# Gate/up groups of a SwiGLU with both gated halves on VectorE, small loads on GpSimd's queue, later casts

### Which function is being tuned?

```
for l in range(4):                              # x: 2048 x 1024 per core
    proj = x @ w_in[l]                          # xa, gb, gc (384 each), p (256), u, v (384 each)
    ya = gb * conv3(gc * xa);  yb = pool(p);  yc = u * (w_spatial @ norm(v) + b)   # u, v after gelu
    h = layer_norm(ALPHA * x + concat(ya, yb, yc) @ w_o[l])
    g, u = h @ w_gate_up[l]                     # 2816 columns each
    x = layer_norm(ALPHA * h + (silu(g) * u) @ w_down[l])
```

### Which lines change?

In a gate/up group the fourth result sum and the second product go from GpSimd to DVE; the silu of the second half no longer waits for that sum and writes to PSUM. DVE makes the weight sums in the middle of a group; in a slab of ten the first one comes one group later than before. Small parameters go from SyncE's queue to GpSimd's, so that SyncE issues x with three small loads after the fourth tile. In layer 0 casts, transposes and evictions of the next block's tiles stand later in the block. In later layers one eviction stands ahead of the block's first gelu.

```
             def copy_w(g):
                 e.wait_ge(m_fv2, g + 1)
+                if g >= 2:
+                    e.wait_ge(v_o2, g - 2 + 1)
...
             def silu_2(g):
-                e.wait_ge(g_c22, g + 1)
-                e.activation(out=FV[g % 2], in_=FV[g % 2], func=AF.Silu).then_inc(a_g2, 1)
+                e.wait_ge(v_c12, g + 1)
+                e.activation(out=PS[where[("fy", g)]][:], in_=FV[g % 2], func=AF.Silu).then_inc(a_g2, 1)
...
                 for n in range(NG):
                     first = l == 0 and n < NG - 1
+                    if n == 0 and l > 0:
+                        evict(xtile(l - 1, 1, 10))
...
+            def sum_22(g):
+                e.wait_ge(v_t22, g + 1)
+                e.wait_ge(v_c12, g + 1)
+                e.tensor_tensor(out=FW[g % 2], in0=FV[g % 2], in1=PS[where[("fu", g)]][:], op=ALU.subtract).then_inc(v_c22, 1)
...
+            def product_2(l, h, m):
+                g = group(l, h, m)
+                e.wait_ge(a_g2, g + 1)
+                e.wait_ge(v_c22, g + 1)
+                e.tensor_tensor(out=ACT_[:, m - 12 if m >= 12 else m, 512:1024], in0=PS[where[("fy", g)]][:], in1=FW[g % 2], op=ALU.mult).then_inc(v_o2, 1)
...
                     conv_taps(l, n, 0)
-                    if l == 0 and n == 0:
-                        spatial_weights(0)
+                    if first:
+                        cast_in(4 * n + 4)
                     conv_z(l, n, 1)
                     conv_out(l, n, 0)
                     if first:
-                        cast_in(4 * n + 6)
+                        cast_in(4 * n + 5)
...
                             sum_21(g)
                             sum_12(g)
-                            if m0 < m < m0 + nm - 2:
-                                weight_sums_1(l, h, m + 2)
+                            late = m0 + 1 if s == 1 else m0 - 1
+                            if m != late - 1 and m < m0 + nm - 2:
+                                weight_sums_1(l, h, m + 2 if m != late else m + 1)
                             if m > m0:
                                 product_1(l, h, m - 1)
+                                product_2(l, h, m - 1)
                             sum_11(g)
+                            if m != late - 1 and m < m0 + nm - 2:
+                                weight_sums_2(l, h, m + 2 if m != late else m + 1)
                             part_22(g)
-                            if m == m0:
+                            sum_22(g)
+                            if m == late:
                                 weight_sums_1(l, h, m + 2)
-                            if m < m0 + nm - 2:
                                 weight_sums_2(l, h, m + 2)
...
-            def gated(l, h, m):
...
+            column_params(0)
             value_weights(0)
             loads_to(8)
+            e.dma_start(out=maskT[:], in_=c_maskT_d).then_inc(d_mask, 16)
+            spatial_params(0)
...
                 if i == 3:
-                    e.dma_start(out=maskT[:], in_=c_maskT_d).then_inc(d_const, 16)
                     e.dma_start(out=PINV[:], in_=c_pinv_d).then_inc(d_const, 16)
...
-                    mixer_params(0)
```

More of the change, by code:

```diff
@@ L171, in build_program @@
         d_x = [sem(f"d_x{i}") for i in range(NT)]
-        d_id, d_const, d_par, d_wsp, d_gb, d_wp, d_out = (sem(n) for n in ("d_id", "d_const", "d_par", "d_wsp", "d_gb", "d_wp", "d_out"))
+        d_id, d_const, d_par, d_bt, d_mask, d_wsp, d_gb, d_wp, d_out = (sem(n) for n in ("d_id", "d_const", "d_par", "d_bt", "d_mask", "d_wsp", "d_gb", "d_wp", "d_out"))
         d_w = [sem(f"d_w{r}") for r in range(SLOTS)]
@@ L183, in build_program @@
         (v_id, v_cast0, v_sum, v_mean, v_m2, v_var, v_vn, v_pch, v_pd, v_z, v_y, v_conv, v_sga, v_sg, v_wmt, v_res, v_nm, v_ve, v_gam, v_beta,
-         v_wsum, v_bsum, v_c21, v_c12, v_c11, v_t22, v_wread, v_bread, v_o1) = (
+         v_wsum, v_bsum, v_c21, v_c12, v_c11, v_t22, v_wread, v_bread, v_o1, v_o2, v_c22) = (
             sem(n) for n in ("v_id", "v_cast0", "v_sum", "v_mean", "v_m2", "v_var", "v_vn", "v_pch", "v_pd", "v_z", "v_y", "v_conv", "v_sga", "v_sg",
-                             "v_wmt", "v_res", "v_nm", "v_ve", "v_gam", "v_beta", "v_wsum", "v_bsum", "v_c21", "v_c12", "v_c11", "v_t22", "v_wread", "v_bread", "v_o1"))
-        g_init, g_veps, g_vpow, g_vsub, g_halo, g_keep, g_padd, g_lpow, g_c22, g_o2 = (
-            sem(n) for n in ("g_init", "g_veps", "g_vpow", "g_vsub", "g_halo", "g_keep", "g_padd", "g_lpow", "g_c22", "g_o2"))
+                             "v_wmt", "v_res", "v_nm", "v_ve", "v_gam", "v_beta", "v_wsum", "v_bsum", "v_c21", "v_c12", "v_c11", "v_t22", "v_wread", "v_bread", "v_o1", "v_o2", "v_c22"))
+        g_init, g_veps, g_vpow, g_vsub, g_halo, g_keep, g_padd, g_lpow = (
+            sem(n) for n in ("g_init", "g_veps", "g_vpow", "g_vsub", "g_halo", "g_keep", "g_padd", "g_lpow"))
         where = {}
@@ L327, in plain_blocks @@
                     e.wait_ge(a_xt, xtile(l, 0, 8 * h + 7) + 1)
-                ou = bank(("fu", g), v_t22, g + 1)
+                ou = bank(("fu", g), v_c22, g + 1)
                 product(ou, s[:, 1], lambda k: XT[:, k, c0:c0 + 512], True, m_fu)
@@ L343, in summed_blocks @@
                 product(ox, w[:, 3], lambda k: XT[:, 4 + k, c0:c0 + 512], True, m_fx)
-                oy = bank(("fy", g), v_c12, g + 1)
+                oy = bank(("fy", g), v_o2, g + 1)
                 product(oy, w[:, 0], lambda k: XT[:, k, c0 + 512:c0 + 1024], True, m_fy)
@@ L372, in down @@
                     if i == 4:
-                        e.wait_ge(g_o2, group(l, h, m0 + nk - 1) + 1)
+                        e.wait_ge(v_o2, group(l, h, m0 + nk - 1) + 1)
                     for nh in range(2):
@@ L393, in tensor_program @@
                     chunk(l, n, "p", 1, m_p, a_p, pair(l, n, 1) + 1)
-                    if first:
-                        transposes(4 * n + 4)
                     if l > 0 and n < 3:
@@ L403, in tensor_program @@
                             pool_out(l, n, j)
-                        if first:
-                            transposes(4 * n + 5 + j)
+                        if first and j > 0:
+                            transposes(4 * n + 3 + j)
                         if l > 0 and n == 2 and j == 0:
@@ L409, in tensor_program @@
                         chunk(l, n, "u", j, m_u, a_u, triple(l, n, j) + 1)
+                        if first and j < 2:
+                            transposes(4 * n + 6 + j)
                         spatial(l, n, j)
@@ L501, in copy_v @@
                 if g >= 2:
-                    e.wait_ge(g_o2, g - 2 + 1)
+                    e.wait_ge(v_c22, g - 2 + 1)
                 e.activation(out=FV[g % 2], in_=PS[where[("fv", g)]][:], func=AF.Copy).then_inc(a_fv, 1)
@@ L529, in scalar_program @@
                         if n == 0:
-                            evict(xtile(l - 1, 1, 10))
                             squares(l - 1, 1, 15)
@@ L535, in scalar_program @@
                             cast(l - 1, 1, 15)
-                    if first:
-                        evict(4 * n + 4)
                     for j in range(3):
@@ L540, in scalar_program @@
                         if n == 0 and j == 0:
-                            e.wait_ge(d_par, 144 * (l + 1))
+                            e.wait_ge(d_par, 48 * (l + 1))
                         conv_tap(l, n, j)
@@ L544, in scalar_program @@
                             pool_out(l, n, j)
-                        if first:
-                            evict(4 * n + 5 + j)
+                        if first and j > 0:
+                            evict(4 * n + 3 + j)
                         if l > 0 and n == 2 and j == 0:
@@ L550, in scalar_program @@
                         gate_gelu(l, n, j)
+                        if first and j < 2:
+                            evict(4 * n + 6 + j)
                     if n < 2 and l > 0:
@@ L571, in scalar_program @@
                                 silu_1(g - 1)
-                                silu_2(g - 1)
                             copy_w(g)
+                            silu_2(g)
                         silu_1(g)
-                        silu_2(g)
                         if s == 0:
@@ L676, in spatial_weights @@
                 e.wait_ge(d_wsp, 32 * (l + 1))
+                e.wait_ge(d_mask, 16)
                 if l > 0:
@@ L770, in part_22 @@
                 e.wait_ge(v_c11, g + 1)
-                e.tensor_tensor(out=FW[g % 2], in0=FW[g % 2], in1=PS[where[("fu", g)]][:], op=ALU.add).then_inc(v_t22, 1)
+                e.tensor_tensor(out=PS[where[("fu", g)]][:], in0=FW[g % 2], in1=PS[where[("fu", g)]][:], op=ALU.add).then_inc(v_t22, 1)
+            def sum_22(g):
+                e.wait_ge(v_t22, g + 1)
+                e.wait_ge(v_c12, g + 1)
+                e.tensor_tensor(out=FW[g % 2], in0=FV[g % 2], in1=PS[where[("fu", g)]][:], op=ALU.subtract).then_inc(v_c22, 1)
             def product_1(l, h, m):
@@ L794, in vector_program @@
```

(60 more changed lines are left out.)

### Where does the old version spend its time?

The page is one execution under the profiler, slowest core; times in us unless marked ns, Lnnn a source line. Parts: engine busy times, 40 slices in busy tenths (PEclk is TensorE's granted clock), DMA queues, the critical chain, the costliest instruction groups (busy, mean ns, idle before and its releaser), DMA issues.

```text
span 2607.3 us, 42407 instructions; the slowest of 8 cores (2581.3 to 2607.3 us)
## 1 busy us (share of the span) xinstructions
PE 2484.6 (95%) x12512; PEld 1155.0 (44%) x12512; DVE 2024.8 (78%) x3417; ACT 1088.8 (42%) x1728; POOL 975.0 (37%) x1185
## 2 busy tenths in 40 slices
PE   4889999999999999999999999999999999999998
PEld 2344444444444444444444444444444444444443
DVE  3668877778787886787878888768777888777887
ACT  2335434344443543443444353434344454343323
POOL 3241524343444251442534334335144424243432
PEclk8999999999999999999999999999999999999999
DMA  9003627445323164452630334536352034374552
GB/s 216 18 6 53 100 54 124 74 73 90 56 54 57 18 113 75 81 91 48 118 65 17 58 66 75 97 52 117 64 97 41 17 57 82 49 124 79 105 129 83
DMA packets 59438, 195.19 MB, mean 75 GB/s; under 512 B 9808, under 2 KB 12624, under 8 KB 59216
## 3 DMA queue, kind: packets, MB, share of 16 engines
q0 software_dynamic: 46784, 164.78, 36.7%
q1 hardware_dynamic: 12432, 27.71, 3.6%
HBM read 348.83 MB, written 8.39 MB: 137 GB/s over the span
## 4 chain that ended last, share of the span: by engine, by line
PE 80%; DVE 8%; issue 5%; DMA 3%; ACT 1%; SPq 1%; DVEq 0%; POOL 0%; POOLq 0%; ACTq 0%
PE P L317 37%; PE P L361 23%; PE P L275 9%; PE P L312 7%; DMA W<-w_gu_t 2%; PE P L251 2%; DVE SM L598 1%; PE P L265 1%; DMA X<-x 1%; DVE VW L744 1%; DVE SM L603 1%; PE P L295 1%; DVE SM L601 1%; DVE VW L743 1%; DVE X L687 1%
## 5 line engine op out<-in xcount | busy, mean ns | idle before, releaser
L361 PE MATMUL P<-W,BIG 128*128 128x512 bf16 x2816 | 617.1, 379 | 0.0
L275 PE MATMUL P<-XT,W 128*128 128x512 bf16 x1792 | 418.1, 389 | 12.4 <-ACT XT L434 7.6
L361 PEld LDWEIGHTS P<-W,BIG 128*128 128x128 bf16 x2816 | 273.8, 98 | 322.6
L687 DVE SCALAR_TENSOR_TENSOR X<-X,P 128x512 f32<-128x512 f32 x384 | 258.2, 684 | 168.9 <-PE P L361 142.9
L317 PE MATMUL P<-TR,W 128*128 128x512 bf16 x1408 | 338.7, 384 | 29.0 <-DVE VR L756 29.0
L317 PE MATMUL P<-XT,VW 128*128 128x512 bf16 x1408 | 332.8, 380 | 0.3 <-DVE BIG L776 0.3
L317 PE MATMUL P<-XT,W 128*128 128x512 bf16 x1408 | 332.6, 379 | 0.3 <-DVE XT L730 0.3
L275 PEld LDWEIGHTS P<-XT,W 128*128 128x128 bf16 x1792 | 174.5, 100 | 223.9 <-issue 36.3
L479 ACT ACTIVATE SQ<-X,MV 128x1024 bf16<-128x1024 f32 x128 | 147.0, 1148 | 283.9 <-DVE MV L695 283.9
L497 ACT ACTIVATE VR<-P 128x512 f32<-128x512 f32 x176 | 104.8, 596 | 378.1 <-PE P L317 308.2
L982 POOL TENSOR_TENSOR MV<-MV,CNH 128x1 f32<-128x1 f32 x128 | 75.6, 591 | 447.1 <-DVE MV L701 447.1
(11 more groups left out here) (85 smaller groups left out, 3485.3 us busy)
## 6 DMA issues: line engine op xcount, KB each, us to landing
W<-w_gu_t POOLq DMA_DIRECT2D x176, 512.0 KB, 9.3
W<-w_dn_t POOLq DMA_DIRECT2D x88, 512.0 KB, 5.3
W<-w_chunks POOLq DMA_DIRECT2D x28, 512.0 KB, 8.6
X<-x SPq DMA_DIRECT2D x16, 512.0 KB, 15.3
W<-w_o_t POOLq DMA_DIRECT2D x16, 512.0 KB, 9.8
out<-X SPq DMA_DIRECT2D x16, 512.0 KB, 2.7
GBUF<-ln_g SPq DMA_DIRECT2D x8, 512.0 KB, 4.8
BBUF<-ln_b SPq DMA_DIRECT2D x8, 512.0 KB, 7.5
```

The costliest lines, as they stand in the source:

```text
L275: r = e.matmul(o[:], lhsT=w[:, half, k, :], rhs=XT[:, k, n * 512:(n + 1) * 512], start=(k == 0), stop=(k == 7))
L361: r = e.matmul(o[:], lhsT=ACT_[:, k, i * 128:(i + 1) * 128], rhs=ws[k // 2][:, k % 2, nh * 512:(nh + 1) * 512], start=(k == 0), stop=(k == ...
L687: e.scalar_tensor_tensor(out=xs, in0=xs, scalar=alpha, in1=PS[where[("o", k)]][:], op0=ALU.mult, op1=ALU.add, accum_out=None if kn is None ...
```

### What were the times without the change?

| what | value |
|---|---|
| time, median of 3 | 2613.39 us |
| profiled execution | 2608.86 us, span 2607.3 us |
| PE busy / DVE / ACT / POOL | 2484.6 / 2024.8 / 1088.8 / 975.0 us |
| weight sum L743, L744, L750, mean on DVE | 892, 678, 686 ns |
| fourth sum on POOL (L990), mean by buffer | 1467 and 1445 ns |
| 0 to 84 us: PE busy, granted clock | 43.90 us, 0.86 |
| 84 to 265 us: PE busy, granted clock | 163.08 us, 0.96 |
| chain that ended last | PE 80%, DVE 8%, issue 5%, DMA 3% |

### Did it help?

Run time stayed within half a per cent, down by 0.28%.

The changed kernel took 2605.16 us (median of 10 runs) beside 2613.22 us of the kernel before; the ratio is 0.9972, interval 0.9959 to 0.9985. That is a gain of some 7 us where 55 were forecast. Some executions of every kernel are slowed by a lower clock on one die or both; the medians include them, the ratios and intervals do not. The profiled execution of the changed kernel has a span of 2603.6 us.

What follows compares the result with a forecast made beforehand. TensorE was taken to bound the kernel, with its idle time and the lower clock after idling to be won: 2613 - 36 (start) - 18 (slab heads) - 6 (layer start) + 5 (lost slack) = 2558 us; range 2530 to 2600.

Steps and rivals of the forecast that it cites:

- 5 for lost slack: Gate/up groups: 5 us charged because DVE takes over two operations per group and just fits.
- 36 of the 47 us back: Kernel start: 39 us of open cast waits plus some 8 us of slow matmuls, of which 36 us return.
- The 8 us for slow matmuls: First 84 us: at granted clock 0.86, some 8 us more go in slow matmuls.
- Casts later, x without gaps: Start: x transfers follow each other without small parameters between; casts come later, behind work needing no new tile.
- Slab heads, "18 us": Gate/up slab heads: 29.0 us wait behind a late-loaded weight sum; half counted, with some clock, 18 us gained.
- still needed one group later: Slab heads: the two sums go first, but the weight sum is needed one group later, so half is counted.
- some 6.0 us, just fits: Gate/up group: DVE's work after the change, some 6.0 us, just fits TensorE's 6.05 us.
- The strongest way to be slower: Gate/up groups: DVE limits at 6.7 us, 176 groups cost 114 us, about 2667 us; slower by over 2%: 0.05.
- Layer start, 6 us: Layer start: the 7.6 us wait for an eviction goes since that eviction now stands first; 6 us gained.

### Why was the prediction wrong?

The forecast was 2558 us; the kernel takes 2605.16, some 7 us less than before instead of 55. The main cause is that the gain at the start was given back to another load: TensorE, freed of the wait for x, stood 30.0 us at the first product with the pooling weights, four loads of 8 KB that the change left at the end of GpSimd's queue, behind 4 MB of weights and the nine small loads put ahead of them. With these four loads moved ahead, and nothing else changed, the kernel took 2590.11 us, 15 us less. The second cause is in the gate/up slabs (runs of twelve or ten groups), which became longer instead of shorter.

By stages, from the slowest core of the profile before to that of the profile after (2607.3 to 2603.6 us), the start gained 8.9 us where 36 were forecast, the slabs lost 6.8 where 13 were to be won (18 at their heads less 5 for lost slack), and the later mixers gained 1.2 where 6 were.

- **Start, "36 of the 47 us back".** It gave 7.3 us (203.8 to 196.5 us until the first output projection, median of the cores). The step that failed put the next wait at nothing: what the first block would wait for after x was not looked up. The pooling weights had landed at 47.1 us before, only 3 us ahead of the tile of x that TensorE stood for, and landed at 64.4 us after the change. The size was also too high. With the pooling weights early the start gained 26.5 us, and TensorE then stood 9.38 us for the masked spatial weights; with the mask and the spatial weights early as well it gained 26.7, and the wait went to a chunk of the projection weights. These two orders gave no more than 27 us. Whether a third would, one that holds back what the first block does not need, is open: with the pooling weights early, four tiles of x for the second block landed ahead of the spatial weights. The 8 us for slow matmuls look too many as well: before the change PE was busy 43.5 us up to the end of the first block (234 matmuls, granted clock 0.86) and 36.8 us in the second (206 matmuls, 0.92), 6.7 us less with fewer matmuls.
- **Casts later, x without gaps.** This mechanism was right: the fifth tile of x landed at 29.8 us instead of 50.1, and the wait for casts fell from 56.4 to 21.5 us.
- **Slab heads, "18 us" gained.** The sign was wrong, and so was the reading behind it. The prediction took all 29.0 us of waiting on the first result sum for waits behind a weight sum whose load was late. Only 13.9 us were that; 14.6 us were eight waits of 1.8 us in the slabs of twelve, and there TensorE now waits 14.2 us on the fourth sum instead. In the slabs of ten it waits 22.5 us on the third group's weight sum, which the change makes one group later: eight times at least 1.86 us (14.9 us), and the rest where the load is late even so (on the slowest core that group's weights landed 12.2 to 14.6 us after the slab's start, against 10.9 to 11.8 before). The prediction named this price ("still needed one group later") and took it for half of the gain; it was more than all of it. A slab of ten whose loads were early took 63.34 us instead of 61.66. With the gate/up part of the change alone on the old kernel the time was 2616.22 us, ratio 1.0021 (1.0011 to 1.0031). Putting that weight sum back into the first group shortened those slabs to 62.12 us but brought DVE's wait for late loads from 7.3 back to 20.6 us, and the time stayed at 2605.05 us. The two orders trade one wait for the other. Why the loads are late on some cores is open.
- **DVE in a group, "some 6.0 us, just fits".** Right: both engines run at 6.05 us per group, and the weight sums shrank to 683 and 418 ns. The strongest way to be slower, DVE as the limit of each group, did not happen inside a slab. But a DVE as full as that makes a weight sum too late when it is asked for only one group ahead of its use, and that is where the ten-column slabs lost.
- **Layer start, 6 us.** The wait of 7.6 us for an eviction went, but the later mixers became only 1.4 us shorter (405.7 to 404.3). In the first block of each later layer TensorE now waits 2.0 to 2.7 us, 6.6 us in all, for the pooling chain on DVE, some 5 us after the place of the old wait; it is the likely heir. That was not tried by itself.

On the cores whose gate/up loads came early, the profiled execution of the changed kernel is longer (2585.7 to 2590.1 us on four cores, against 2581.3 to 2583.4 on three before): there the slabs lost more than the start won. The slowest core, which sets the time, is one with late loads, and there the change still wins. The gain in time thus stands on cores that had waited for late loads before.

### What carries over to other kernels?

When a wait is removed, look up when each later input of that stage lands: the next one may be only a few microseconds behind, and a queue keeps its order (issued last, the pooling weights landed last on GpSimd's queue), so put a tiny load ahead of the large ones if it is needed first. Where all transfers together are busy until a given time, moving one load forward moves another back: here the first block ended at 69.7 and 69.9 us with two orders, each time after a wait of 8 to 9 us for a different load. A wait's total can hold waits of different causes; split it by stage and by core before it is priced. An engine that just fits into the pace of the bound one cannot catch up, so a shift of work by one group has to be checked in the group that receives it.

### What was not expected of the hardware?

A load of 8 KB landed 48.3 us after its issue, because of what stood ahead of it in its queue; issued ahead of the eight large loads it landed after at most 13.9 us. In the same time loads of the two queues landed by turns (chunk weights at 28.8, 33.8 and 39.2 us, tiles of x at 29.8, 35.6 and 40.1 us). The Trainium skill, "DMA: Bandwidth & Descriptors", section "Queues, rings and completion order", says that each DMA engine takes the queues that have work in turn, packet by packet; these landings agree.
